# The first head pair's query and key parts are made in columns of already projected tokens, and its first scores are taken between the last value tiles

## The diff under test

The last value pass takes its token tiles in the order 4, 5, 0, 1, 2, 3. After the first four of them, the rounded queries and keys of the first head pair are written into HL2, into columns of tokens whose tiles are done. ScalarE does so after the fourth value copy, ahead of the fifth. TensorE takes the scores of unit 0 after the fifth tile and those of unit 1 after the sixth. ScalarE takes the exponentials of unit 0 ahead of the last value copy. In PSUM, scores now use banks 4 to 7 and transposes and outputs banks 0 to 3, and the buffers of the later pairs and of the probabilities are shifted by one.

```diff
 
+V1_ORDER = [tuple(range(6))] * 3 + [(4, 5, 0, 1, 2, 3)]
+
+
 def qk_sums(i):
...
     for v in range(4):
-        for t in range(6):
+        for t in V1_ORDER[v]:
             g(("v1", v, t))
...
             KS1 = sb("KS1", [P, 2, 2, N1], F32R, s)
+            NAPT = sb("NAPT", [P, 2, 2, 512], F32, s)
             NAP = sb("NAP", [P, 3, 2, 512], F32, s)
-            NAPT = sb("NAPT", [P, 2, 2, 512], F32, s)
+            seams = [HL2[:].rearrange("p k n -> p (k n)")[:, N1 * k + NX:N1 * k + N1 + P * 2] for k in range(5)]
+            QS_FIRST, KS_FIRST = seams[0:2], seams[2:4]
+            KC_FIRST = (seams[4][:, 0:N1 - NX], seams[4][:, N1 - NX:2 * (N1 - NX)])
         with ExitStack() as s:
...
             if kind in ("v1", "v4"):
-                return GROUP[kind, i // 2, 5 if kind == "v1" else 4]
+                return GROUP[kind, i // 2, V1_ORDER[i // 2][5] if kind == "v1" else 4]
             if kind == "down":
...
                 pool.wait_ge(r_done, k + 1)
-                p, r = NAP[:, k % 3], na_small("r", k).rearrange("p (e o) -> p e o", o=1)
+                p, r = NAP[:, (k + 2) % 3], na_small("r", k).rearrange("p (e o) -> p e o", o=1)
                 nc.gpsimd.tensor_tensor(p, p, r.broadcast_to([P, 2, 512]), ALU.mult).then_inc(p_norm, 1)
...
                     qk_root(i - 2)
+            def v_copy(w, t):
+                g = GROUP["v1", w, t]
+                full(g)
+                nc.scalar.activation(V1[:, t, 256 * w:256 * w + 256], pair(g)[:, 0:256], ACT.Copy)\
+                  .then_inc(ps_free[g % 4], 1)
+
+            def q_upper(m):
+
+                if m >= 2:
+                    act.wait_ge(s_full, 4 * (m - 1))
+                to = QS1[:, (m + 1) % 2, 0, :] if m else QS_FIRST[0]
+                nc.scalar.activation(to, QT1[:, m, :], ACT.Copy).then_inc(qk_hi, 1)
+
+            def k_upper(m):
+                if m == 0:
+                    nc.scalar.activation(KS_FIRST[0], KT1[:, 0, 0:NX], ACT.Copy)
+                    nc.scalar.activation(KC_FIRST[0], KT1[:, 0, NX:N1], ACT.Copy).then_inc(qk_hi, 1)
+                    return
+                nc.scalar.activation(KS1[:, (m + 1) % 2, 0, :], KT1[:, m, :], ACT.Copy).then_inc(qk_hi, 1)
+
             for w in range(4):
                 ahead(TILE["v1", 2 * w])
-                for t in range(6):
-                    g = GROUP["v1", w, t]
-                    full(g)
-                    nc.scalar.activation(V1[:, t, 256 * w:256 * w + 256], pair(g)[:, 0:256], ACT.Copy)\
-                      .then_inc(ps_free[g % 4], 1)
+                for t in V1_ORDER[w][0:6 if w < 3 else 4]:
+                    v_copy(w, t)
                     if w == 0 and t == 2:
...
                         qk_root(14)
-                ahead(TILE["v1", 2 * w + 1])
+                if w < 3:
+                    ahead(TILE["v1", 2 * w + 1])
                 if w == 0:
...
                     qk_root(15)
-
-            def q_upper(m):
-
-                if m >= 2:
-                    act.wait_ge(s_full, 4 * (m - 1))
-                nc.scalar.activation(QS1[:, m % 2, 0, :], QT1[:, m, :], ACT.Copy).then_inc(qk_hi, 1)
-
-            def k_upper(m):
-                nc.scalar.activation(KS1[:, m % 2, 0, :], KT1[:, m, :], ACT.Copy).then_inc(qk_hi, 1)
+            act.wait_ge(qk_done, 16)
+            q_upper(0)
+            k_upper(0)
+            v_copy(3, 2)
 
...
                 for e in range(2):
-                    nc.scalar.activation(NAP[:, k % 3, e, :], ps[:, 2 * (k % 2) + e, :], ACT.Exp, bias=na_small("nmx", k)[:, e:e + 1],
+                    nc.scalar.activation(NAP[:, (k + 2) % 3, e, :], ps[:, 4 + 2 * (k % 2) + e, :], ACT.Exp, bias=na_small("nmx", k)[:, e:e + 1],
                                          accum_out=na_small("acc", k)[:, e:e + 1]).then_inc(p_done, 1)
...
                     act.wait_ge(o_full, k - 1)
-                nc.scalar.activation(NAPT[:, k % 2], ps[:, 4:6, :], ACT.Copy).then_inc(pt_done, 1)
+                nc.scalar.activation(NAPT[:, k % 2], ps[:, 0:2, :], ACT.Copy).then_inc(pt_done, 1)
 
...
                 act.wait_ge(o_full, 4 * m + 4)
-                nc.scalar.activation(OH2[:, m, :], ps[:, 6 + m % 2, :], ACT.Copy).then_inc(o_hi, 1)
-
-            q_upper(0)
-            k_upper(0)
+                nc.scalar.activation(OH2[:, m, :], ps[:, 2 + m % 2, :], ACT.Copy).then_inc(o_hi, 1)
+
             for k in range(NS + 7):
...
                     na_exps(k)
+                if k == 0:
+                    v_copy(3, 3)
+                    ahead(TILE["v1", 7])
                 if t < 2 and m + 1 < KT_D:
...
                 dve.wait_ge(qk_hi, 2 * m + 1)
-                nc.vector.tensor_tensor(QS1[:, m % 2, 1, :], QT1[:, m, :], QS1[:, m % 2, 0, :].bitcast(F32), ALU.subtract)
+                hi, lo = (QS1[:, (m + 1) % 2, x, :] for x in range(2)) if m else QS_FIRST
+                nc.vector.tensor_tensor(lo, QT1[:, m, :], hi.bitcast(F32), ALU.subtract)
 
...
                 dve.wait_ge(qk_hi, 2 * m + 2)
-                nc.vector.tensor_tensor(KS1[:, m % 2, 1, :], KT1[:, m, :], KS1[:, m % 2, 0, :].bitcast(F32), ALU.subtract)\
-                  .then_inc(qk_lo, 1)
+                if m == 0:
+                    nc.vector.tensor_tensor(KS_FIRST[1], KT1[:, 0, 0:NX], KS_FIRST[0].bitcast(F32), ALU.subtract)
+                    nc.vector.tensor_tensor(KC_FIRST[1], KT1[:, 0, NX:N1], KC_FIRST[0].bitcast(F32), ALU.subtract)\
+                      .then_inc(qk_lo, 1)
+                    return
+                hi, lo = (KS1[:, (m + 1) % 2, x, :] for x in range(2))
+                nc.vector.tensor_tensor(lo, KT1[:, m, :], hi.bitcast(F32), ALU.subtract).then_inc(qk_lo, 1)
 
...
                 dve.wait_ge(bias_done, 3 * m + NA_KIND[t] + 1)
-                two = ps[:, 2 * (k % 2):2 * (k % 2) + 2, :]
+                two = ps[:, 4 + 2 * (k % 2):4 + 2 * (k % 2) + 2, :]
                 s = two[:, :, 0:256].rearrange("p e (c r) -> p e r c", r=GRID_R)
...
                 dve.wait_ge(o_hi, m + 1)
-                nc.vector.tensor_tensor(OL2[:, m, :], ps[:, 6 + m % 2, :], OH2[:, m, :].bitcast(F32), ALU.subtract)\
+                nc.vector.tensor_tensor(OL2[:, m, :], ps[:, 2 + m % 2, :], OH2[:, m, :].bitcast(F32), ALU.subtract)\
                   .then_inc(o_ready, 1)
...
                     weights(t0 + e)
-                for t in range((n + P - 1) // P):
+                for t in V1_ORDER[w] if kind == "v1" else range((n + P - 1) // P):
                     g = GROUP[kind, w, t]
...
                     qk_sum(j)
-            for w in range(4):
-                values("v1", (HH2, HL2), w, N1, last_sums if w == 0 else None)
-
             def all_empty(g):
...
                     pe.wait_ge(p_done, 2 * (k - 1))
+                else:
+                    g = GROUP["v1", 3, k]
+                    pe.wait_ge(ps_free[g % 4], turn(g) + 1)
                 if t == 0:
...
                     for i, (a, b) in enumerate(QK_PARTS):
+                        if m:
+                            q, key = QS1[:, (m + 1) % 2, a, :], KS1[:, (m + 1) % 2, b, first:first + 256]
+                        else:
+                            q, key = QS_FIRST[a][:], (KC_FIRST[b][:, 0:256] if to else KS_FIRST[b][:, first:first + 256])
                         for e in range(2):
                             rows = slice(64 * e, 64 * e + 64)
-                            ins = nc.tensor.matmul(ps[:, 2 * (k % 2) + e, to:to + 256], QS1[rows, m % 2, a, t * P:(t + 1) * P],
-                                                   KS1[rows, m % 2, b, first:first + 256], start=(i == 0), stop=(i == 2))
+                            ins = nc.tensor.matmul(ps[:, 4 + 2 * (k % 2) + e, to:to + 256], q[rows, t * P:(t + 1) * P], key[rows],
+                                                   start=(i == 0), stop=(i == 2))
                 ins.then_inc(s_full, 1)
...
                     for i in range(4):
-                        ins = nc.tensor.transpose(ps[:, 4 + e, i * P:(i + 1) * P], NAP[:, k % 3, e, i * P:(i + 1) * P], c_("ident"))
+                        ins = nc.tensor.transpose(ps[:, e, i * P:(i + 1) * P], NAP[:, (k + 2) % 3, e, i * P:(i + 1) * P], c_("ident"))
                 ins.then_inc(pt_full, 1)
...
                         val = V1[:, n, cols] if n < 6 else V1s[:, n - 6, cols]
-                        ins = nc.tensor.matmul(ps[64 * e:64 * e + 64, 6 + m % 2, t * P:(t + 1) * P], val,
+                        ins = nc.tensor.matmul(ps[64 * e:64 * e + 64, 2 + m % 2, t * P:(t + 1) * P], val,
                                                NAPT[:, k % 2, e, i * P:(i + 1) * P], start=(i == 0), stop=(i == 3))
...
 
+            def first_scores(t):
+                if t in (2, 3):
+                    na_s(t - 2)
+
+            for w in range(4):
+                values("v1", (HH2, HL2), w, N1, last_sums if w == 0 else first_scores if w == 3 else None)
             all_empty(GROUP["out2", 0])
-            pe.wait_ge(qk_done, 16)
             for k in range(NS + 4):
```

(2 more changed lines are left out.)

## The computation

```python
q = _heads(hx, w[:, :hd], na_q_g[j])
k = _heads(hx, w[:, hd:2 * hd], na_k_g[j])
v = _heads(hx, w[:, 2 * hd:])
k_c = _heads(hc, w[:, hd:2 * hd], na_k_g[j])
v_c = _heads(hc, w[:, 2 * hd:])
...
s_loc = jnp.einsum('bwhd,brwchd->bhwrc', q_r, k_win).astype(jnp.float32) * scale
s_loc = s_loc + jnp.transpose(bias, (0, 2, 1, 3)).astype(jnp.float32)[None]
s_ctx = jnp.einsum('bwhd,bnhd->bhwn', q_r, k_ctx).astype(jnp.float32) * scale
s = jnp.concatenate([s_loc.reshape(b, h, GRID_W, n_loc), s_ctx], axis=-1)
p = jax.nn.softmax(s, axis=-1).astype(v.dtype)
...
return (jnp.einsum('bhwrc,brwchd->bwhd', p_loc, v_win)
        + jnp.einsum('bhwn,bnhd->bwhd', p_ctx, v_ctx))
```

## Baseline

| | before |
|---|---|
| median of 3 runs (lowest to highest) | 2262.72 us (2261.09 to 2267.88) |
| the profiled execution | 2260.53 us, span 2258.7 us |
| PE busy | 2127.0 us (94%) |
| DVE busy | 1231.8 us (55%) |
| ACT busy | 796.2 us (35%) |
| POOL busy | 675.9 us (30%) |
| TensorE clock granted, mean | 0.967 of full speed |

### Its profile

The page is one execution under the profiler, slowest core; times in us unless marked ns, Lnnn a source line. Parts: engine busy times, 40 slices in busy tenths (PEclk is TensorE's granted clock), DMA queues, the critical chain, the costliest instruction groups (busy, mean ns, idle before and its releaser), DMA issues.

```text
span 2258.7 us, 33098 instructions
## 1 busy us (share of the span) xinstructions
PE 2127.0 (94%) x13426; PEld 1828.8 (81%) x13426; DVE 1231.8 (55%) x1617; ACT 796.2 (35%) x1292; POOL 675.9 (30%) x314
## 2 busy tenths in 40 slices
PE   5998989999999998998999999999999896999987
PEld 3888878888888886898777888888898685988866
DVE  5885777544465546671954322223789425067752
ACT  4213232212122215443863333223333633255542
POOL 1332223222222222322983444444031224300002
PEclk9999999999999999999999999999998897999998
DMA  8343415233242321232222333333222010221111
GB/s 305 135 147 120 150 32 179 89 98 116 84 154 97 121 58 47 74 71 61 32 56 75 108 89 95 99 93 94 71 81 65 11 57 29 84 66 57 57 47 38
DMA packets 74954, 199.93 MB, mean 89 GB/s; under 512 B 25296, under 2 KB 26576, under 8 KB 74832
## 3 DMA queue, kind: packets, MB, share of 16 engines
q1 hardware_dynamic: 73648, 197.60, 28.6%
q10 hardware_dynamic: 1184, 0.61, 0.1%
HBM read 194.51 MB, written 2.10 MB: 87 GB/s over the span
## 4 chain that ended last, share of the span: by engine, by line
PE 83%; DVE 7%; POOL 4%; ACT 2%; issue 2%; DMA 1%; SPq 0%; DVEq 0%; ACTq 0%
PE ps L2108 59%; PE ps L2228 6%; PE ps L2595 5%; PE ps L2123 3%; POOL NAP L883 2%; PE ps L2644 1%; DVE ada_acc L1435 1%; DMA ADA<-stream 1%; PE ps L2619 1%; PE ps L2631 1%; PE ps L2291 1%; PE ps L2148 1%; DVE UC L1815 1%; DVE S L1731 1%; POOL S L853 1%
## 5 line engine op out<-in xcount | busy, mean ns | idle before, releaser
L836 POOL TENSOR_TENSOR WL<-raw,WH 128x1024 fp32r<-128x1024 f32 x215 | 524.2, 2441 | 1289.4 <-ACT WH L933 1289.3
L933 ACT ACTIVATE WH<-raw 128x1024 fp32r<-128x1024 f32 x260 | 274.0, 1056 | 487.7 <-PE ps L2108 458.9
L2108 PE MATMUL ps<-HH,WH 128*128 128x512 f32 (+2 forms) x1560 | 416.8, 333 | 4.2 <-DVE HL L1917 2.5
L2108 PE MATMUL ps<-HL,WH 128*128 128x512 f32 (+2 forms) x1560 | 415.7, 333 | 0.0
L2108 PE MATMUL ps<-HH,WL 128*128 128x512 f32 (+2 forms) x1560 | 413.8, 332 | 0.0
L2108 PEld LDWEIGHTS ps<-HH,WH 128*128 128x128 f32 x1560 | 250.0, 188 | 39.0 <-DVE HL L1917 2.7
L2108 PEld LDWEIGHTS ps<-HH,WL 128*128 128x128 f32 x1560 | 249.8, 188 | 31.2
L2108 PEld LDWEIGHTS ps<-HL,WH 128*128 128x128 f32 x1560 | 249.8, 188 | 30.6
L2108 PE MATMUL ps<-GH,WH 128*128 128x512 f32 (+1 forms) x896 | 266.2, 355 | 3.0 <-issue 3.0
L2108 PE MATMUL ps<-GL,WH 128*128 128x512 f32 (+1 forms) x896 | 266.3, 355 | 0.0
L2108 PE MATMUL ps<-GH,WL 128*128 128x512 f32 (+1 forms) x896 | 264.3, 352 | 0.0
(11 more groups left out here) (279 smaller groups left out, 3399.6 us busy)
## 6 DMA issues: line engine op xcount, KB each, us to landing
raw<-stream SPq DMA_DIRECT2D x260, 512.0 KB, 3.6
ring<-stream SPq DMA_DIRECT2D x80, 512.0 KB, 3.8
ADA<-stream SPq DMA_DIRECT2D x4, 2048.0 KB, 19.2
XT<-rpb SPq DMA_DIRECT2D x128, 24.0 KB, 2.4
XT<-xT SPq DMA_DIRECT2D x1, 2048.0 KB, 8.6
out<-XT SPq DMA_DIRECT2D x8, 256.0 KB, 2.0
V1s<-V SPq DMA_DIRECT2D x6, 256.0 KB, 4.7
XT<-ctxT SPq DMA_DIRECT2D x1, 1024.0 KB, 11.1
```

Source lines behind the costliest of these rows:

```text
L836: nc.gpsimd.tensor_tensor(WL[:, slot, :], raw[:, slot, :], WH[:, slot, :].bitcast(F32), ALU.subtract).then_inc(lo_done[slot], 1)
L933: nc.scalar.activation(WH[:, slot, :], raw[:, slot, :], ACT.Copy).then_inc(hi_done[slot], 1)
L2108: ins = nc.tensor.matmul(pair(g)[:, cols], lhs, x[:, k, cols], start=first, stop=last)
```

## A guess before measuring

GpSimd was taken to bound attention. The first normalisation 4.3 us earlier, less a bias-load stall of 0 to 0.5 us, gave a net gain of 3.9 us and 2258.8 us, range 2255.4 to 2262.4.

## On the chip

About level: a run takes 0.31% less time than it did.

| | before | after |
|---|---|---|
| median of the timed executions | 2266.8 us (2261.09 to 2268.33, 6) | 2258.06 us (2255.92 to 2259.72, 6) |
| ratio | | 0.9969, 95% interval 0.9957 to 0.9981 |
| the profiled execution | 2260.53 us, span 2258.7 us | 2259.18 us, span 2257.4 us |
| mean granted clock in it | 0.967 | 0.968 |

What follows compares the result with a forecast made beforehand.

Steps and rivals of the forecast that it cites:

- GpSimd sets the pace: In attention, between 1085 and 1164, GpSimd is busy 77.51 of 79.00 us and TensorE's transposes follow it.
- The first normalisation 4.3 us earlier: At the start of attention, GpSimd's first normalisation was to start near 1064.1 instead of 1068.43.
- 0.5 us of TensorE waiting for the roundings: Last value pass: TensorE was to wait some 0.5 us after the fifth tile for rounding and subtraction to end near 1057.0.
- the first scores' 1.0 us: Last value pass: the scores of unit 0 were to cost TensorE 1.0 us ahead of the last tile.
- The short idle gap of 0.89 us: Start of attention: GpSimd's second normalisation was to keep a short idle gap similar to before.
- a stall of 0 to 0.5 us: Early attention: the third pair's bias loads land near 1079.7, GpSimd wants them at 1079.6, so it waits 0 to 0.5 us.
- The shift of the values: After the last value copy: that copy, this shift and the third pair's bias loads were to come 2.2 us later.
- the rival by which late loads eat up the gain: Early attention: loads landing 4 us later than reckoned and a longer wait for roundings starve GpSimd; 2264 us, no separate chance.
- That the stretch is the whole of it: Whole kernel: the forecast time counted only the net gain of 3.9 us, carried to the end of attention.

## Afterwards

### Why the prediction was right in its direction and its mechanism, and short in its size

**Main cause.** The change takes GpSimd's first normalisation of the attention from 14.77 to 9.99 us after a mark ahead of the change (the fourth value copy of the last pass), because the first head pair's roundings and subtractions no longer stand between the last value tile and the first scores. GpSimd has next to no spare time in attention (98% busy), so this comes through to the output projection: 116.30 us from the mark before, 111.79 after. This time is the stretch. With only the tile order and the places in memory changed it took 116.60; with the roundings early but all scores after the last tile, 112.10; with GpSimd alone delayed by 5.35 us in the changed kernel, 115.60. With the roundings ScalarE's weight copy of 1.05 us, which stood ahead of them, also moved out of the way; no run shows what that alone is worth.

**GpSimd sets the pace, and work elsewhere is worth what it moves the first normalisation: this held.** Against a start at 14.77 and a stretch of 116.30 us, starts of 9.99, 10.41 and 10.57 us gave stretches of 111.79, 112.17 and 112.10. Further in, one more multiplication on GpSimd, which takes 1.04 us when nothing holds it up, was put ahead of the normalisations of four units of steady work, and lengthened each period of four units by 1.0 us at a granted clock of 1.00, with TensorE's busy time falling from 50.89 to 47.95 us in 52. So GpSimd sets the pace there too. Some 1.2 us of each 12.3 us in which it is shown busy are hold-ups against VectorE's subtractions, and they were 1.2 us with the added work as well.

**The first normalisation 4.3 us earlier: it was 4.78.** Each piece was close: 0.5 us of TensorE waiting for the roundings were 0.30, the first scores' 1.0 us were 0.98. The start, forecast 10.4 us after the mark (1064.1 less 1053.7), was at 9.99. The short idle gap of 0.89 us that the forecast kept ahead of the second normalisation was not there.

**Less a stall of 0 to 0.5 us, as the third pair's bias is loaded later: it was 0.71, and a wait of 0.61 us for a reciprocal was not foreseen.** The shift of the values, behind which these loads queue, was issued 1.70 us later, not 2.2. The addition that waited for the bias could start 25.8 us after the mark, close to the 26.0 of the forecast; the stall was longer because GpSimd wanted it at 25.1 us and not at 25.9. So the rival by which late loads eat up the gain did not come about. The wait for the reciprocal goes with TensorE's clock, as far as two traces show: in the execution with the four added multiplications, which runs the same instructions up to there, the granted clock stayed at 1.00 where it was 0.76 in the changed kernel's trace, that wait was missing, the wait for the bias was 0.97 us, and attention stood 0.94 us further ahead. The prediction had no term for this. The net of 4.51 us in the stretch stands against 3.9 forecast; without the lower clock it would be about 5.4 us, an estimate from 4.51 and 0.94.

**That the stretch is the whole of it: not borne out, and the cause is open.** The forecast of 2258.8 us lay close to the measured 2258.06, and that is partly luck: it was 3.9 us off a median of 2262.72 from three executions, while with six the median of before was 2266.8, 4.1 us higher. The ratio gives a gain of 7.0 us (4.3 to 9.7), or 0.31%, barely in the class "faster by over 0.3%", to which the prediction gave a chance of 0.13; the interval reaches into the class within 0.3%, to which it gave 0.83. The forecast 3.9 us lies outside the interval, the 4.51 us of the stretch just inside. Some 2.5 us are not found in the stage that was changed. The two traces don't hold them either: outside the stretch the changed kernel's is 3.2 us the slower (4.51 less 1.3), 1.93 us of it ahead of the mark, and 1.1 us around 1600, where these windows, of before and then of after (the same work, 2.5 us earlier), show the granted clock:

```profile
1580.00:1620.00 40.00, 35.28 (x255) 33.88 (x254) 28.77 (x39) 15.22 (x23) 1.91 (x1) 0.91 0.18 53
```

```profile
1577.50:1617.50 40.00, 35.27 (x246) 33.82 (x245) 27.70 (x38) 15.26 (x23) 1.95 (x1) 0.87 0.17 53
```

The executions of the kernel before spread from 2260.7 to 2269.4 us, and the longer of them have a lower mean granted clock (0.961 to 0.965 in those of 2264.0 us and more, 0.966 to 0.967 in those below); the changed kernel's lie between 2255.9 and 2259.7 us at 0.967 to 0.970. That points to the clock elsewhere in the kernel. By their ratios, the kernel that keeps only the new placement gained 2.0 us on the kernel before without any gain in the stretch (its interval, 0.9979 to 1.0003, includes no difference), and the one with GpSimd delayed gained 2.0 us more than its stretch; but the one with the four added multiplications, which has all of the change, gained 1.2 us less than its stretch (0.2 against 1.44). So the runs don't tie the surplus to the placement. Both traces of the kernel before are of executions of 2260.5 and 2261.0 us, so where the longer ones spend their time, and whether the change has a part in it, stays open.

### What to carry to other kernels

Where one engine works without a gap through a stage, measure how long after the previous stage it gets its first piece, and shorten that chain: here preparing the operands of the first unit ahead of the last tiles was worth 4.2 us, while moving the first unit's scores too brought no gain that these traces can resolve (111.79 and 112.17 us with it, 112.10 without). Measure such a change from a mark ahead of it to a mark behind it, since stages that nobody touched vary by 1 to 3 us between executions, and take more than one trace before you read anything into less than 1 us: the same instructions reached the twelfth unit 45.22 and 46.16 us after the mark, at different granted clocks. And before moving an instruction on ScalarE, look where its table load will go: the load of 1.28 us was hidden in a gap, and with one copy moved ahead of it, it delayed the first exponential and the first normalisation started 0.42 us later.

### What was not expected of the hardware

A duration shown for GpSimd holds the time in which it waits for VectorE's two-operand instructions, and theirs the time they wait for GpSimd: a 0.67 us subtraction took 1.66 us, a 1.89 us normalisation 2.60 us, and the same added multiplication 1.04, 1.41, 1.51 and 1.63 us, so that four in a row at the start of attention were shown as 5.35 us, while four spread over its steady work lengthened it by 4.0. And two executions of the same instructions, with TensorE busy the same 2.58 of 5.00 us just before, were granted different clocks in the 7 us that followed: 0.76 in one, 1.00 in the other. The lower one made three pieces of TensorE's work 4.71 us long instead of 3.16, and attention stood 0.94 us further back at its twelfth unit, though GpSimd and not TensorE sets its pace. That it costs as much each time is not shown: with 0.85 granted between 1062 and 1085 us (the two kernels with their last copy or their scores in another order) the stretches are only 0.3 to 0.4 us longer than with 0.93 (the changed one).
